# Up projections of 256 tokens: a joint product of 512 columns against three products of 256

## The diff under test

In the stages of 256 tokens each block now takes three products of 256 columns into the lower half of the bank. ScalarE's copy and VectorE's addition are gone; the centre tap and the outer taps read the sum from PSUM, and a bank is freed by the second outer tap, which follows the first outer tap of the pair's other tile. The stage of 512 tokens keeps its instructions.

```diff
-            def tile_joint(*key, head=None):
-                w = piece()
-                b = open_("V", *key)
-                for k in range(KD):
-                    settle(mm(b.rearrange("p (s n) -> p s n", s=2), w[0][:, k, :], hHL[:, :, k, 0:SEQ], k == 0, False))
-                    ins = mm(b[:, 0:SEQ], w[1][:, k, :], hH[:, k, 0:SEQ], False, k == KD - 1)
...
-                        if ntok == SEQ:
-                            tile_joint(ph, "up", j, g, head=ph + ("ffn",) if (j, g) == (0, 0) else None)
-                        else:
-                            tile_split(ntok, ph, "up", j, g, head=(ph + ("ffn",), 3) if (j, g) == (0, 0) else None)
+                        tile_split(ntok, ph, "up", j, g, head=(ph + ("ffn",), ntok // P - 1) if (j, g) == (0, 0) else None)
...
-            def ffn_taps_joint(ph, wname, l, cs=()):
-                def add_taps(n):
...
-                    v.wait_ge(low_half, at("low_half", ph, j, g))
-                    v.tensor_tensor(u, u, bank("V", ph, "up", j, g)[:, 0:SEQ], ALU.add).then_inc(V_free, told("V_free", ph, "up", j, g))
-                    if n:
-                        add_taps(n - 1)
...
-                ffn_taps_joint(ph, "conv_w", l, MOD1[l]["ffn"])
+                ffn_taps(ph, SEQ, "conv_w", l, MOD1[l]["ffn"])
...
-                            if ntok == SEQ:
-                                u = cbuf(2 * j + g)[:, SEQ:2 * SEQ]
-                                copy(u, b[:, SEQ:2 * SEQ]).then_inc(low_half, mark("low_half", ph, j, g))
-                                if j or g:
-                                    centre(2 * j + g - 1)
-                                continue
                             u = j + g * NJ
                             ac.activation(cbuf(2 * j + g)[:, 0:ntok], b[:, 0:ntok], ACT.Identity,
                                               scale=col(wname, l * 132 + 44 + u), bias=col(bname, l * 44 + u)).then_inc(centre_tap, mark("centre_tap", ph, j, g))
```

More of the change, by code:

```diff
@@ L238, in build @@
         ffn_act = sem("ffn_act")
-        taps_added = sem("taps_added")
-        low_half = sem("low_half")
         filter_abs = sem("filter_abs")
@@ L286, in build @@
                block2_in, "centre_tap": centre_tap, "cond_silu": cond_silu, "dil_heads": dil_heads,
-               "exp_done": exp_done, "ffn_act": ffn_act, "taps_added": taps_added, "low_half": low_half, "filter_abs": filter_abs, "filter_ready":
+               "exp_done": exp_done, "ffn_act": ffn_act, "filter_abs": filter_abs, "filter_ready":
                filter_ready, "gain1_in": gain1_in, "gain_row_in": gain_row_in, "first_gain_in": first_gain_in, "gate_cols": gate_cols, "gate_stored": gate_stored, "gate_in": gate_in, "query_heads": query_heads, "key_heads": key_heads, "fourier_sum": fourier_sum, "fourier_out": fourier_out,
@@ L863, in hyena_filter @@
                               "V", (ph, "KF", f))
-            def tile_joint(*key, head=None):
-                w = piece()
-                b = open_("V", *key)
-                for k in range(KD):
-                    if head:
-                        have_rows(head, NT - 1, k)
-                    settle(mm(b.rearrange("p (s n) -> p s n", s=2), w[0][:, k, :], hHL[:, :, k, 0:SEQ], k == 0, False))
-                    ins = mm(b[:, 0:SEQ], w[1][:, k, :], hH[:, k, 0:SEQ], False, k == KD - 1)
-                    block_read(ins, key, k)
-                ins.then_inc(V_full, mark("V_full", *key))
-                owed.append(piece_used)
             def mix_rows(l):
@@ L1146, in product @@
                     gp.wait_ge(residual_updated, at("residual_updated", ph, "mix", ntok // P - 1))
-                if ntok == SEQ:
-                    gp.wait_ge(taps_added, at("taps_added", ph, j, 1))
-                else:
-                    gp.wait_ge(V_free, at("V_free", ph, "up", j, 1))
+                gp.wait_ge(V_free, at("V_free", ph, "up", j, 1))
                 gp.tensor_tensor(act[:, j, 0:ntok], cbuf(2 * j)[:, 0:ntok], cbuf(2 * j + 1)[:, 0:ntok], ALU.mult).then_inc(ffn_act, mark("ffn_act", ph, j))
@@ L1609, in first_low, with ffn_taps @@
                 v.tensor_tensor(hL[:, 0, 0:ntok], act[:, 0, 0:ntok], hH[:, 0, 0:ntok].bitcast(F32), ALU.subtract).then_inc(first_split, told("first_split", ph, 0))
-            def ffn_taps(ph, ntok, wname, l):
+            def ffn_taps(ph, ntok, wname, l, cs=()):
                 for j in range(NJ):
@@ L1615, in ffn_taps @@
                     b, k = [], []
-                    if j == 2:
+                    if ph == ("b2", 0) and j == 2:
                         mix_columns(l + 1)
-                    if j == 3:
+                    if ph == ("b2", 0) and j == 3:
                         take_rows(64, ("b2", l + 1), "rows")
+                    if j == 1:
+                        for c in cs:
+                            modulation_col(0, c)
                     for g in range(2):
@@ L1622, in ffn_taps @@
                         if (j, g) == (NJ - 1, 1):
-                            first_low(ph, ntok, act2)
+                            first_low(ph, ntok, act1 if ph[0] == "b1" else act2)
                         v.wait_ge(V_full, at("V_full", ph, "up", j, g))
@@ L2013, in _ @@
                 transition(ph, "out", "mix", ph + ("ffn",), first_piece[ph, "up"], MOD2[l]["ffn"])
[L2014 to L2017, removed]
+                ffn_taps(ph, ntok, "w_ffn_conv_2", l)
                 splits_to(first_piece[ph, "down"] + NJ - 1, 0)
@@ L2194, in ffn_centre @@
             def ffn_centre(ph, ntok, wname, bname, l):
[L2196 to L2201, removed]
                 for j in range(NJ + 1):
-                    if j == NJ and ntok == SEQ:
-                        centre(2 * NJ - 1)
                     if j == NJ:
@@ L2238, in ffn_centre @@
                     if j >= 1:
[L2239 to L2242, removed]
+                        ac.wait_ge(V_free, at("V_free", ph, "up", j - 1, 1))
                         o = cbuf(2 * (j - 1))[:, 0:ntok]
```

## What the kernel has to compute

```python
def conv_ffn_2(h, w_up, w_c, b_c, w_down):
    u = dwconv3(h @ w_up, w_c, b_c)            # 1024 -> 2 * 2816
    gate, val = jnp.split(u, 2, axis=-1)
    return (jax.nn.silu(gate) * val) @ w_down

def dwconv3(u, w, b):
    up = jnp.pad(u, ((0, 0), (1, 1), (0, 0)))
    return up[:, :-2] * w[0] + up[:, 1:-1] * w[1] + up[:, 2:] * w[2] + b
```

## Where the time went without the edit

| what | value |
|---|---|
| measured, median of 3 runs | 1642.03 us (1640.47 to 1642.69) |
| the profiled execution's own time | 1637.84 us |
| its span | 1636.0 us |
| TensorE (PE) busy | 1574.3 us, 96% |
| weight loads (PEld) busy | 1269.2 us, 78% |
| VectorE (DVE) busy | 1107.4 us, 68% |
| ScalarE (ACT) busy | 834.6 us, 51% |
| GpSimd (POOL) busy | 266.9 us, 16% |
| granted TensorE clock, mean | 0.993 |

### Profiler output for the unedited kernel

How to read it: one execution, slowest core, us unless ns; L and a number is a source line. 1 busy time by engine, 2 the same in 40 slices (tenths; PEclk the granted TensorE clock), 3 DMA queues, 4 the chain that set the end, 5 groups by cost and what they waited for, 6 DMA issues and landing times. The chain is left out here.

```text
span 1636.0 us, 22526 instructions
## 1 busy us (share of the span) xinstructions
PE 1574.3 (96%) x8450; PEld 1269.2 (78%) x8450; DVE 1107.4 (68%) x1833; ACT 834.6 (51%) x1527; POOL 266.9 (16%) x323
## 2 busy tenths in 40 slices
PE   8999999999989999999988999999999998999998
PEld 7667888787657788778846878888888786688886
DVE  5686899556856999755776554444433487689974
ACT  5556676445645666542355543333321454567753
POOL 2000011800003111800000000111083000001163
PEclk9999999999999999999999999999999999999999
DMA  8556866555559754562278352333233244257652
GB/s 276 175 185 190 218 182 193 192 184 171 193 203 250 192 157 159 189 198 84 78 283 262 106 150 83 98 103 103 89 118 103 78 145 120 78 151 196 188 195 82
DMA packets 267317, 261.72 MB, mean 160 GB/s; under 512 B 9009, under 2 KB 208977, under 8 KB 266570
## 3 DMA queue, kind: packets, MB, share of 16 engines
q1 hardware_dynamic: 262986, 246.15, 48.8%
q0 software_dynamic: 3936, 13.82, 2.5%
q10 hardware_dynamic: 288, 0.33, 0.1%
HBM read 259.12 MB, written 1.13 MB: 159 GB/s over the span
## 5 line engine op out<-in xcount | busy, mean ns | idle before, releaser
L584 PE MATMUL psv<-hHL,wH 128*128 128x512 f32 (+1 forms) x1952 | 636.7, 389 | 6.8 <-DVE hHL L1407 3.4
L1339 DVE TENSOR_TENSOR wL<-ring,wH 128x1024 fp32r<-128x1024 f32 (+2 forms) x364 | 449.3, 1238 | 223.0 <-ACT wH L2032 219.9
L2032 ACT ACTIVATE wH<-ring 128x1024 fp32r<-128x1024 f32 (+2 forms) x364 | 377.1, 1040 | 270.6 <-PE psv L584 227.9
L584 PE MATMUL psv<-hHL,wL 128*128 128x256 f32 (+1 forms) x1504 | 463.7, 308 | 0.0
L584 PEld LDWEIGHTS psv<-hHL,wH 128*128 128x128 f32 x1952 | 363.0, 188 | 90.4 <-DVE wL L1339 7.5
L584 PE MATMUL psv<-wH,hHL 128*128 128x512 f32 (+3 forms) x872 | 293.6, 386 | 7.4 <-DVE hHL L1609 2.6
L584 PEld LDWEIGHTS psv<-hHL,wL 128*128 128x128 f32 x1504 | 283.2, 188 | 15.8
L584 PE MATMUL pss<-wH,hHL 128*128 128x512 f32 (+3 forms) x872 | 290.9, 383 | 1.0 <-ACT scr L2032 1.0
L584 PEld LDWEIGHTS psv<-wH,hHL 128*128 128x128 f32 x872 | 162.9, 188 | 46.7 <-DVE wL L1339 9.5
L584 PEld LDWEIGHTS pss<-wH,hHL 128*128 128x128 f32 x872 | 162.9, 188 | 33.7 <-issue 2.6
L1151 POOL TENSOR_TENSOR W<-scr 128x256 f32<-128x256 f32 (+1 forms) x88 | 82.8, 940 | 576.3 <-ACT scr L2244 576.3
(11 more groups left out here) (279 smaller groups left out, 1597.9 us busy)
## 6 DMA issues: line engine op xcount, KB each, us to landing
ring<-in_w_up SPq DMA_DIRECT2D x176, 512.0 KB, 5.2
ring<-in_w_mod SPq DMA_DIRECT2D x96, 512.0 KB, 4.9
ring<-in_w_down SPq DMA_DIRECT2D x88, 512.0 KB, 4.2
ring<-in_w_in SPq DMA_DIRECT2D x52, 512.0 KB, 4.7
ring<-in_w_out SPq DMA_DIRECT2D x32, 512.0 KB, 4.9
ring<-in_w_in SPq DMA_DIRECT2D x8, 384.0 KB, 5.8
W<-gate_scratch POOLq DMA_DIRECT2D x3, 1024.0 KB, 5.3
ring<-in_w_in SPq DMA_DIRECT2D x8, 288.0 KB, 6.5
```

The lines of the kernel that those rows point to most:

```text
L584: return pe.matmul(o, a, b, start=start, stop=stop, skip_group_check=True)
L1339: v.tensor_tensor(lo, raw, hi.bitcast(F32), ALU.subtract).then_inc(piece_split, told("piece_split", p))
L2032: return ac.activation(o, i, ACT.Copy)
```

## Measured

New time over old: 1.0062, so slower.

The changed kernel takes 1650.38 us (median of 4 runs, 1649.67 to 1652.30) against 1641.25 us for the kernel before in the same comparison: ratio 1.0062, 95% interval 1.0047 to 1.0076. It is slower by 9.1 us.

The account below looks back on a forecast made before the run. The prediction took TensorE to bound the up projections of the 256-token stages. It summed +8 us for the products, +4 for held banks and -2.4 at stage ends to about +9 us: 1651 us, range 1642 to 1659.

Parts of the forecast that it names:

- the same 768 columns in three products instead of two cost about 8 us: Up projections of the three 256-token stages: three products for two in 1056 blocks cost TensorE about +8 us in all.
- banks held longer cost about 4 us where the second block's filter takes two banks between tiles: In one stage, four times between tiles, longer-held banks no longer hide the filter: about 1 us each, +4 us.
- shorter queues give back 0.8 us at each of three ends: At the end of each 256-token stage, a shorter VectorE queue gives back perhaps 0.8 us, -2.4 us in all.
- what the change removes lies beside a TensorE that doesn't wait: In the 256-token stages, ScalarE's copy and VectorE's addition don't hold up TensorE; removing them counts only at a stage's end.

## Afterwards

### Why the prediction came true, and which of its steps did not

The main cause of the loss is TensorE's pace: three products of 256 columns take 0.360 us a block where a product of 512 and one of 256 take 0.347 to 0.353 us; over the three stages that is 8.7 us in the mean of three profiles of each kernel. With the three products alone put into the kernel before, and its old readers kept, it took 1651.41 instead of 1641.07 us, as much as the whole change (1650.38 us). With the new readers alone and the joint product kept it took 1636.55 us. The two parts, +10.3 and -4.5 us, don't add up to the whole of +9.1 us; no run places the other 3.3 us. The forecast was 1651 us, in a range of 1642 to 1659.

- **Step "the same 768 columns in three products instead of two cost about 8 us": right.** TensorE worked without pause in the first and the last of these stages, and the new form could be read off before the run where the kernel used it already: 14 blocks of the Hyena projection in 5.04 us, 0.360 us each. The changed kernel has 0.3600 us in all three stages, and the first and last grew by 1.95 and by 2.73 us in the mean of three profiles (4.3 us against the first profile alone). By the pace alone, gaps and ends left aside, the three stages grew by 2.3, 3.3 and 3.1 us, 8.7 us together. The forecast's own figures (2.4, 2.4 and 4.6 us for the three stages) would have made 9.3 us and not 8, and its terms then +11 us; the slip did no harm.
- **Why three products cost more: not settled.** With the third product cut from 256 to 128 columns a block still takes 0.349 to 0.353 us, and with its weights cut to 64 columns as well 0.3467 us. So neither its own columns nor the width of its own weights sets the price of a block: the next product begins 0.06 us after the short one, but the two full products then take 0.45 us together instead of 0.40. That a full-width weight load has to come in for each product would fit, as eight products of only 24 columns with full weights start 0.11 us apart elsewhere in the kernel; no run tests it in these stages, and it would not give the whole 0.120 us. The Trainium skill (TensorE: Matmul & The Clock Gate, "Back-to-back issue gap") lists 262 cycles for an isolated product of 256 columns and 518 for one of 512: an estimate by these figures would make 0.3275 us of three and 0.325 us of two products, a loss of 2.6 us over 1056 blocks. The traces don't agree, 0.360 and 0.347 to 0.353 us, and the measurement decides.
- **Step "banks held longer cost about 4 us where the second block's filter takes two banks between tiles": wrong in place and size.** Those four gaps (2.46 and 3.80 us, twice each) did not move; the first of them lasts 2.46 us in both kernels (timeline of the low-weight products on either side of it; before, then after):

```profile
553.95 0.28 PE L584 MATMUL psv<-hHL,wL 128*128 128x256 f32 x1
...
556.41 0.28 PE L584 MATMUL psv<-hHL,wL 128*128 128x256 f32 x1
```

```profile
553.57 0.28 PE L582 MATMUL psv<-hHL,wL 128*128 128x256 f32 x1
...
556.03 0.28 PE L582 MATMUL psv<-hHL,wL 128*128 128x256 f32 x1
```

  The longer holding showed in one place that the sum did not name, the end of the second stage: there the first product of the down projection waits 1.83 us for an outer tap of the last pair, which frees its bank, where 0.88 us of waiting for the first low part of the features stood before. It costs about 1 us, not 4 (before, then after):

```profile
656.38 0.47 PE L584 MATMUL psv<-wH,hHL 128*128 128x512 f32 x1 [0.88 <-DVE hHL L1609]
```

```profile
658.13 0.47 PE L582 MATMUL psv<-wH,hHL 128*128 128x512 f32 x1 [1.83 <-DVE scr L1512]
```

- **Step "shorter queues give back 0.8 us at each of three ends": too large.** In the first profiles the first and last stage ended 0.35 and 0.41 us sooner, the second 0.95 us later.
- **Step "what the change removes lies beside a TensorE that doesn't wait": wrong for the second stage.** There TensorE did wait 3.3 us, four times, for VectorE's split of weights, and 0.6 us after (2.8 to 3.3 and 0.6 to 1.5 us over the three profiles of each). In that stage the slower pace (351 blocks x 0.0107 us = 3.8 us in the first profiles) was paid back by 4.1 us less in the gaps (all intervals between blocks over 0.42 us, less one block each, add up to 23.5 us before and 19.4 us after), and with 1 us at its end it grew by only 0.6 us (0.95 us in the mean of three profiles).
- **What was not in the forecast:** the up stages account for 5.6 us in the mean of three profiles of each kernel: +8.7 for the pace, -3.3 for the gaps of the second stage, +1.0 for its end and -0.7 for the other two ends. Another 5.0 us lie between the second and the last one, in code that the change leaves alone, where TensorE waits for ScalarE in an attention that also waits for weights, and its granted clock falls for some microseconds: 790.0, 790.1 and 793.7 us before, 795.4, 795.3 and 798.0 us after. One profile in three of the kernel before had that fall, and all seven of the changed kernel and of the four kernels made from the two in the experiments. The runs don't settle whether the change lengthens these waits or chance did. So the pace was foreseen and the total came so close by luck: +4 for the filter gaps was not there, and about as much came from a stretch that had no term.

### What to carry to other kernels

Count the products and not only the columns: on an engine that never pauses, dividing a product of 512 columns into two of 256 cost 0.007 to 0.013 us each time here, and the relief of the other engines did not pay for it (two engines lost 132 instructions each, and the kernel lost 9.1 us). Before such a change look for a stage that uses the new form already and take its pace from the starts over many blocks. When the terms of a sum are a few microseconds, profile both kernels more than once, since one stage's pace and one lapse of the clock here moved by 2 to 4 us between runs of the same kernel.

### What the hardware showed that was not expected

- A block whose third product has 64 weight columns and 128 columns of data still takes 0.3467 us, against 0.3533 us with full-width weights in that product (last stage, one run each). The Trainium skill (TensorE: Matmul & The Clock Gate, "LDWEIGHTS (loading the stationary operand)") puts a load's time in ns at its columns divided by 1.2, an estimate of 107 ns for 128 columns and 53 ns for 64. The recorded loads agree in the difference, 0.14 us for the narrow load and 0.19 us for a full one, but of these 0.05 us the block gained only 0.007.
- The joint form has two paces at the same granted clock of 1.00: 0.3467 us and 0.3533 us a block. The last stage of the kernel before had the first in one profile and the second in two, 2.3 us apart. What chooses is open.
- The granted clock fell from 2.4 to 1.2 GHz (0.50) near 890 us, while TensorE waited 4.17 us for a copy in the changed kernel (window, columns as above):

```profile
888.00:890.00 2.00, 0.92 (x9) 0.92 (x11) 1.05 (x5) 1.98 (x4) 0.00 (x0) 0.50 1.08 343
```

  In the kernel before, the wait at this place was 2.42 us in the first profile and passed at full clock, and 2.07 us in the third, where the clock fell. The length of this wait alone doesn't tell the two apart.
